# Another order of work in a two-layer hybrid decoder step: a head's keys convolution one head ahead, and other counts, banks and orders where one stage hands over to the next

## The chip, the cores and the metric

The kernel runs on one core of one Trainium2 chip. The metric is the device time of one execution in microseconds, as a median over several runs: 2789.54 us before, from three runs between 2787.52 and 2790.8 us.

## The reference, cut to what matters

One inference step of two layers, for 1024 prompt tokens and eight sample tokens that share the weights. Layer 0 has four gated-delta heads and four retention heads behind one input projection, layer 1 four mLSTM heads; behind each mixer stand an output projection and an MLP with a squared ReLU.

```python
proj = xn @ w_in                                   # q, k, v and gate of every head
conv_out = silu(causal_conv(qkv_a, buf, w_conv))   # four taps: the token and three before it
q_a = l2norm(q_a) * DK ** -0.5;  k_a = l2norm(k_a)

# gated delta rule, in chunks of c tokens
lower = einsum('ik,jk->ij', k * beta, k) * decay_strict
sol = triangular_solve(lower + I, concat([v * beta, k * beta * exp(g)]))    # u, w
qk = einsum('ik,jk->ij', q, k) * decay_causal
def step(s, xs):                                   # a scan over the chunks
    v_new = u_c - w_c @ s
    o = (q_c * exp(g)) @ s + qk_c @ v_new
    return s * exp(g_last) + k_dec.T @ v_new, o
o_a = rmsnorm(o_a, gdn_gain) * silu(g_a)

# retention: queries and keys rotated by position, a fixed decay for each head
o_b = rmsnorm(decayed_linear_attention(rope(q_b), rope(k_b), v_b), ret_gain) * silu(g_b)
h = h + concat([o_a, o_b]) @ w_out
h = h + squared_relu_mlp(rmsnorm(h))               # layer 1: the same with mLSTM heads
```

## The kernel before

All 1032 tokens are computed together, features on the 128 partitions and tokens along the free axis, in three thirds of 344. A weight tile is 128 x 1024 floats. SyncE loads it, and VectorE splits it into a rounded high part (line 804) and the rest (line 807); the activations are kept in two parts likewise, so that each product is three matmuls (high by high, high by low, low by high, line 351). A *step* is these three for one of the eight 128-row pieces of the contraction; a third of a tile is eight steps, a tile 24. Projections go to three PSUM banks, one for each third, which VectorE drains (line 851 for the heads' tiles, line 922 for the output projection's first part), counted in two semaphores (`proj_full`, `proj_drained`; line 859 adds the three that stand for a tile which has no projection of its own, `TAILS`). The other five PSUM banks (MB 0 to 4) serve the mixers: TensorE `claim`s one, which waits until its last reader, VectorE or ScalarE, is done with it, and `publish`es it.

The order on each engine is written out by hand. The mixers are generators: where a mixer yields a name, TensorE weaves in as many projection steps of the next head as a table gives for this name (`DELTA_FILL`, `RETENTION_FILL`, `RETENTION_LAST_FILL` and so on). VectorE and ScalarE run the same heads in their own order; at its own yields VectorE drains the thirds that TensorE's counts make due by then, and splits weights in between. A head has four tiles (gate, keys, queries, values); the last of them (`LATE`, one in layer 0, two in layer 1) is projected only after the head before it has ended.

A delta head, units 0 to 3 in `mixer_ab`:
- TensorE puts rows of cumulative decays into banks 1, 2, 4 and 3, 0 (lines 428 and 432). It sums the squares of the keys over the partitions (line 409), multiplies keys by keys (422), and turns blocks (419). A 128 x 128 triangular matrix for each of eight chunks is then inverted in seven levels (`LEVELS`), each a product on TensorE and a mask on VectorE, both in two halves of four chunks. A scan of eight chunks, the output's norm, and the sample tokens' outer products follow.
- ScalarE loads the sample states by DMA (line 1650), applies the newest tap of the convolution (1652 and 1654), computes the gate's Tanh (1664), the decays with Exp (1660, from banks 1 to 3), the keys' Tanh (1668) and Square (1674), two exponentials of banks 3 and 0 (1678), and reciprocal roots as a logarithm and an exponential (1586 and 1589). Tanh and the logarithm lie in different tables, and each change is a table load.
- VectorE applies the three older taps (966), the gate (962), SiLU (981) and the norm (1004), then the masks of the inversion. The values' third tap, the queries' SiLU and the queries' scale lie between levels 1 to 4 of the inversion.

VectorE's word that a result is there is a semaphore increment in `tell` (line 785), or hangs on the instruction (line 1074 is the last mask of the inversion's start, 1008 the masked products of the keys).

Retention, units 4 to 7: the gate, two rotations on VectorE (lines 1021 to 1023, ScalarE copies the halves), the scaled queries (line 1031), the turned keys scaled out of banks 0 and 1 (line 1040), products of queries and keys in banks 1 and 2, a scan. During the last retention head the output projection of layer 0 begins: `hand` is `out_start`, which makes the low parts of the finished heads' outputs for one third (line 906). `out_partial` computes four tiles of that projection without the last heads, into SBUF slots `PARTIAL`; `out_rest` adds the missing heads, in MB banks (line 668, taken out by VectorE in line 938), and the other four tiles. `mix_split` (line 904) makes the last heads' low parts. Layer 1 begins with a tile of gates, `rows_c`, which VectorE works out in rows, `rows_turned` turns, and VectorE copies out (`gate_cols`, line 1539).

## Time and profile before

| what | value |
| --- | --- |
| median of three runs | 2789.54 us |
| the profiled execution's own time | 2787.88 us |
| its span | 2785.9 us |
| TensorE busy | 2719.1 us (98%) |
| VectorE busy | 1550.8 us (56%) |
| ScalarE busy | 433.0 us (16%) |
| mean granted TensorE clock | 0.992 |

One execution was profiled on the chip. In its rows PE is TensorE, DVE VectorE, ACT ScalarE; `DVEq` and `ACTq` are the instruction queues of these engines (a semaphore increment, a DMA issue), L351 is line 351 of the kernel, and times are microseconds from the span's start unless marked ns. Matmuls are pipelined: one lasts 0.32 us where the next starts 0.16 later. The granted clock (PEclk) is a share of TensorE's full speed.

### The profile page before, as it was taken

The numbers are of one execution on the slowest core, as the hardware profiler recorded it, in microseconds if no ns is written. First come the engines' busy times: TensorE is split into PE (matmuls) and PEld (weight loads), VectorE is DVE, ScalarE is ACT, GpSimd is POOL, SyncE is SP. The second block draws the span as 40 slices with busy tenths as digits, with TensorE's granted clock in tenths as the row PEclk, the third lists the DMA queues.
The fourth block names the chain that finished last, engine by engine and source line by source line (L and its number), as shares of the span: only waits on it lengthen the run. The fifth ranks groups of instructions, "written<-read, shape, count | busy, mean of one in ns | idle before, by whom it ended". The sixth has DMA issues, their size and how long they took to land. (4 is left out here: it accounts for less than half of the span.)

```text
span 2785.9 us, 41603 instructions
## 1 busy us (share of the span) xinstructions
PE 2719.1 (98%) x17354; PEld 2644.0 (95%) x17354; DVE 1550.8 (56%) x2850; ACT 433.0 (16%) x894; POOL 0.2 (0%) x4
## 2 busy tenths in 40 slices
PE   8999999999899999999999999999999999999998
PEld 8888888899899999999999999999899999999998
DVE  8665765556676355364466535445675264462563
ACT  5451442222230000000001121223220000000001
POOL 0000000000000000000000000000000000000000
PEclk9999999999999999999999999999999999999999
DMA  3010011111211111111112112102311111111111
GB/s 139 16 40 17 31 47 39 52 60 60 100 41 47 53 46 46 46 46 49 48 49 92 61 38 71 68 27 77 116 40 52 46 46 46 46 46 53 46 61 61
DMA packets 44986, 150.94 MB, mean 54 GB/s; under 512 B 6024, under 2 KB 11016, under 8 KB 43792
## 3 DMA queue, kind: packets, MB, share of 16 engines
q1 hardware_dynamic: 33984, 115.42, 12.4%
q10 hardware_dynamic: 10832, 32.99, 3.2%
q8 instruction: 138, 2.26, 0.3%
q14 instruction: 32, 0.26, 0.0%
HBM read 130.32 MB, written 18.08 MB: 53 GB/s over the span
## 5 line engine op out<-in xcount | busy, mean ns | idle before, releaser
L351 PE MATMUL proj<-x_hi,w_hi 128*128 128x344 f32 x4572 | 1489.8, 326 | 18.2 <-DVEq L859 8.4
L351 PE MATMUL proj<-x_hi,w_lo 128*128 128x344 f32 x4572 | 1464.3, 320 | 0.0
L351 PE MATMUL proj<-x_lo,w_hi 128*128 128x344 f32 x4572 | 1463.7, 320 | 0.0
L351 PEld LDWEIGHTS proj<-x_hi,w_hi 128*128 128x128 f32 x4572 | 863.8, 189 | 33.6 <-issue 25.6
L351 PEld LDWEIGHTS proj<-x_lo,w_hi 128*128 128x128 f32 x4572 | 863.4, 189 | 1.7
L351 PEld LDWEIGHTS proj<-x_hi,w_lo 128*128 128x128 f32 x4572 | 863.3, 189 | 0.0
L1381 DVE TENSOR_TENSOR h<-h,proj 128x344 f32<-128x344 f32 x144 | 73.8, 512 | 372.3 <-PE proj L351 372.3
L807 DVE TENSOR_TENSOR w_lo<-w_raw,w_hi 128x1024 fp32r<-128x1024 f32 x195 | 239.0, 1226 | 7.9 <-DVE state L1147 0.7
L1366 DVE TENSOR_TENSOR mlp_t<-proj,rbc 128x344 f32<-128x344 f32 x192 | 99.0, 515 | 237.8 <-PE proj L351 224.1
L422 PE MATMUL bank<-s,s 128*128 128x128 f32 x1096 | 141.4, 279 | 14.8 <-DVE s L1040 4.5
L422 PEld LDWEIGHTS bank<-s,s 128*128 128x128 f32 x1096 | 129.3, 192 | 25.5 <-DVEq L785 8.9
L851 DVE TENSOR_TENSOR s<-proj,rbc 128x344 f32<-128x344 f32 x156 | 78.8, 513 | 118.2 <-PE proj L351 115.2
L804 DVE CAST w_hi<-w_raw 128x1024 fp32r<-128x1024 f32 x195 | 134.0, 687 | 4.3 <-DVE state L1147 1.2
L1596 ACT ACTIVATE ssq<-h 128x344 f32<-128x344 f32 x9 | 4.3, 481 | 635.6 <-DVE h L894 635.6
L1371 DVE TENSOR_TENSOR x_lo<-mlp_u,x_hi 128x344 fp32r<-128x344 f32 x192 | 99.4, 517 | 6.6
L1368 DVE SCALAR_TENSOR_TENSOR mlp_u<-mlp_t 128x344 f32<-128x344 f32 x192 | 99.3, 517 | 6.6
L1874 ACT ACTIVATE ssq<-h 128x344 f32<-128x344 f32 x3 | 1.4, 481 | 630.7 <-DVE h L1352 630.7
L1370 DVE CAST x_hi<-mlp_u 128x344 fp32r<-128x344 f32 x192 | 65.3, 340 | 6.5
L419 PE MATMUL bank<-consts,s 128*128 128x128 f32 x416 | 57.3, 277 | 6.2 <-DVEq L785 5.7
L419 PEld LDWEIGHTS bank<-consts,s 128*128 128x128 f32 x416 | 46.0, 141 | 13.7 <-DVEq L785 11.5
L1721 ACT ACTIVATE s<-bank 128x128 f32<-128x128 f32 x64 | 17.8, 278 | 258.5 <-PE bank L422 258.5
L966 DVE SCALAR_TENSOR_TENSOR s<-s,vec,s 128x1021 f32<-128x1021 f32 (+2 forms) x36 | 45.3, 1258 | 3.4 <-ACT s L1654 2.3
(323 smaller groups left out, 2021.8 us busy)
## 6 DMA issues: line engine op xcount, KB each, us to landing
w_raw<-w_all SPq DMA_DIRECT2D x204, 512.0 KB, 3.5
h<-x SPq DMA_DIRECT2D x8, 516.0 KB, 9.3
h<-x ACTq DMA_DIRECT2D x8, 516.0 KB, 6.9
h_spill<-h ACTq DMA_DIRECT2D x8, 516.0 KB, 2.6
h<-h_spill ACTq DMA_DIRECT2D x8, 516.0 KB, 5.6
y<-h SPq DMA_DIRECT2D x24, 172.0 KB, 1.9
sample_C<-state_c ACTq DMA_DIRECT2D x4, 1024.0 KB, 6.9
s_state_c<-sample_C ACTq DMA_DIRECT2D x4, 1024.0 KB
```

The costliest lines, as they stand in the source:

```text
L351: last = nc.tensor.matmul(PJ[:, tt, 0:TT], w[slot][:, k, :], x[:, k, tt * TT:(tt + 1) * TT], start=(at == 0 and j == 0), stop=(at == len(o ...
L419: per_chunk(b, reader, half, lambda o, c: nc.tensor.transpose(o, chunk(src, c), ident))
L422: return nc.tensor.matmul(o, l, r, start=start, stop=stop)
L804: nc.vector.tensor_copy(hi[:], src).then_inc(w_hi_done, 1)
L807: tt_(lo[:], src, hi[:].bitcast(F32), ALU.subtract).then_inc(w_split, 1)
L851: return tt_(third(dst, tt), ps, third(rbc, tt), ALU.mult)
L966: return stt(dst[:, sh:SEQ], src[:, 0:SEQ - sh], vcol(w + i), dst[:, sh:SEQ], ALU.mult, ALU.add)
L1366: drain(t, tt, lambda ps, tt: tt_(T_third[:], ps, third(rbc, tt), ALU.mult), g)
L1368: step(stt(U_third[:], T_third[:], 0.0, T_third[:], ALU.max, ALU.mult))
L1370: step(nc.vector.tensor_copy(hi, U_third[:]))
L1371: tt_(lo, U_third[:], hi.bitcast(F32), ALU.subtract).then_inc(x_ready, 1)
L1381: drain(t0 + 8 + c, tt, lambda ps, tt: tt_(hh, hh, ps, ALU.add), g)
```

## The change

- `thirds_at` counts thirds without the tail tiles, in place of `3 * t`; the two increments by 3 that stood for a tail tile go.
- In a delta head, the fill "start" has 14 steps and not 7; on TensorE the sums over partitions and the hidden rows now follow "start", the fills "keys conv" (10) and "keys gate" (4) follow these, and "keys norm" (8, was 11) follows the keys' products and turns.
- The keys' convolution of heads 1 to 3 is done at the end of the head before. The queries' SiLU and the values' taps stand ahead of the inversion. The queries' sums and scale are one level earlier, and so are the products of queries and keys.
- ScalarE does the queries' tap, the gate's Tanh, the keys' Tanh and the keys' Square ahead of the first decays, and the queries' Tanh ahead of the table's change; one pair of table loads in a head goes. The output's scale and the product with the gate stand ahead of "outer".
- Retention begins with the queries' rotation, its gate comes last, its products use banks 4 and 0 in place of 1 and 2, and the last retention head has other counts and makes the low parts of all three thirds ahead of the keys' rotation.
- `out_rest` takes all five MB banks in turn; `PARTIAL` of layer 0 is in another order.
- Layer 1 projects two tiles, turns the gate rows, and projects two more; VectorE's drains and splits beside the gate rows move with it. `mix_split` of the last mLSTM head goes inside that head.

```diff
-PARTIAL = ((3, 0, 1, 2), (2, 3, 4, 5))
+PARTIAL = ((0, 1, 3, 2), (2, 3, 4, 5))
...
-DELTA_FILL = {"start": 7, "keys conv": 10, "keys gate": 8, "keys norm": 11, "keys": 0, "invert": 1,
+DELTA_FILL = {"start": 14, "keys conv": 10, "keys gate": 4, "keys norm": 8, "keys": 0, "invert": 1,
               "level 0": 0, "level 1": 0, "block": 0, "turn": 0, "scan": 1, "state": 2, "residual": 1, "values": 1,
               "rows": 7, "output": 10, "outer": 11}
-RETENTION_FILL = {"gate": 5, "rope q": 10, "rope k": 10, "operands": 10, "scan": 8,
+RETENTION_FILL = {"rope q": 10, "late": 0, "late 2": 0, "rope k": 9, "gate": 6, "operands": 10, "scan": 8,
                   "state": 4, "rows": 7, "outer": 4, "output": 6}
-RETENTION_LAST_FILL = {**RETENTION_FILL, "rope k": 12, "state": 3, "output": 6}
+RETENTION_LAST_FILL = {**RETENTION_FILL, "rope q": 17, "late": 8, "late 2": 14, "rope k": 14, "gate": 4, "operands": 6,
+                       "scan": 4, "state": 2}
...
-MLSTM_LAST_FILL = {**MLSTM_FILL, "state": 4, "rows": 11, "sum": 8, "outer": 6, "output": 10}
+MLSTM_LAST_FILL = {**MLSTM_FILL, "state": 4, "rows": 10, "sum": 7, "outer": 5, "output": 10}
...
+def thirds_at(t):
+
+    return 3 * (t - sum(tail < t for tail in TAILS))
...
-    pe.wait_ge(proj_drained, 3 * t + tt - 2)
+    pe.wait_ge(proj_drained, thirds_at(t) + tt - 2)
...
         yield "start"
-        yield "keys conv"
-        yield "keys gate"
         pe.wait_ge(*n.awaited(act_to_pe))
         over_partitions(ones, s[12], "act", (1, 2, 4))
         for half, b in enumerate((3, 0)):
             claim(b, "act")
             rows_sum(MB[b][:], 0, slice(half * 512, half * 512 + 512), False)
             publish(hide_later(b), b)
-        yield "keys norm"
+        yield "keys conv"
+        yield "keys gate"
     else:
+        yield "rope q"
+        yield "late"
+        yield "late 2"
+        yield "rope k"
         yield "gate"
-        yield "rope q"
-        yield "rope k"
...
         turned((4, 3)[half], "act", k, half)
+    yield "keys norm"
     yield "keys"
...
-    if lv == 2:
+    if lv == 1:
         pe.wait_ge(*n.awaited(act_to_pe))
         over_partitions(ones, s[10], "act", (2, 4, 3))
-    if lv == 4:
+    if lv == 3:
         pe.wait_ge(*n.awaited(to_pe))
         for half in range(2):
             per_chunk((2, 4)[half], "dve", half, lambda o, c: mm(o, chunk(k, c), chunk(q, c)))
...
-    per_chunk(1 + half, "dve", half, lambda o, c: mm(o, chunk(k, c), chunk(q, c)))
+    per_chunk((4, 0)[half], "dve", half, lambda o, c: mm(o, chunk(k, c), chunk(q, c)))
...
-    pe.wait_ge(proj_drained, 3 * t0 + 3)
-    pe.sem_inc(proj_full, 3)
...
-    claim(tt, "dve")
+    b = next(banks)
+    claim(b, "dve")
     for k in range(kt):
         for j, (w, x) in enumerate(((thi, hi), (thi, lo), (tlo, hi))):
-            last = nc.tensor.matmul(MB[tt][:, 0:TT], w[:, k * 4 + n0, :],
...
-    if t + 1 in TAILS:
-
-        all_drained(t)
-        v.sem_inc(proj_drained, 3)
...
+    b = next(banks)
+    ps, part = take(b), third(s[c], tt)
+    tt_(part, part, ps[:, 0:TT], ALU.add).then_inc(*done(b))
...
-    def conv(x):
+    def conv(x, h=h):
         src, dst = s[x], s[4 + x]
         v.wait_ge(*n.awaited(to_dve))
         for i in range(3):
-            step(tap(x, i, src, dst))
-        earlier_rows(x, dst).then_inc(*n.made(to_act))
+            step(tap(x, i, src, dst, h))
+        earlier_rows(x, dst, h).then_inc(*n.made(to_act))
...
-    conv(1)
+    if h == 0:
+        conv(1)
+    n.awaited(to_dve)
+    gate()
+    silu(1).then_inc(*n.made(to_act))
     yield "start"
-    gate()
-    n.awaited(to_dve)
-    silu(1).then_inc(*n.made(to_act))
-    yield "keys conv"
     for i in range(3):
         step(tap(0, i, s[0], q))
     earlier_rows(0, q).then_inc(*n.made(to_act))
+    yield "keys conv"
+    all_drained(T_AB + 4 * unit + 3)
+    tell(to_act)
+    silu(0).then_inc(*n.made(to_act))
     yield "keys gate"
     v.wait_ge(*n.awaited(to_dve))
     tt_(k[:], k[:], s[12][:], ALU.mult).then_inc(*n.made(to_pe))
+    v.wait_ge(*n.awaited(to_dve))
+    for i in range(3):
+        step(tap(2, i, s[2], s[6]))
+    step(earlier_rows(2, s[6]))
     yield "keys norm"
     for half in range(2):
         ps = take(1 + half)
         tt_(chunk(LT, 4 * half, 4), ps[:], chunk(s[17], 4 * half, 4), ALU.mult).then_inc(*done(1 + half))
         tell(to_pe)
+    tell(to_act)
     yield "keys"
...
-    gate()
-    yield "gate"
...
         yield ("rope q", "rope k")[x]
-        if hand and x == 0:
-            hand(0)
+        if x == 0:
+            if hand:
+                hand(0)
+                hand(1)
+            yield "late"
+            if hand:
+                hand(2)
+            yield "late 2"
+    gate()
+    yield "gate"
     all_drained(T_AB + 4 * unit + 3)
...
-    if hand:
-        hand(1)
     yield "operands"
...
-    if hand:
-        hand(2)
     for half in range(2):
-        ps = take(1 + half)
+        ps = take((4, 0)[half])
...
-    all_drained(T_AB + 4 * unit + 3)
...
-    if lv == 1:
-        silu(0).then_inc(*n.made(to_act))
     if lv == 2:
-        step(tap(2, 1, s[2], s[6]))
-    if lv == 3:
         v.wait_ge(*n.awaited(to_dve))
         step(stt(q[:], q[:], QSCALE, s[10][:], ALU.mult, ALU.mult))
-    if lv == 4:
+    if lv == 3:
         for half in range(2):
...
-    if lv == 1:
-        v.wait_ge(*n.awaited(to_dve))
-        step(tap(2, 0, s[2], s[6]))
     if lv == 2:
-        step(tap(2, 2, s[2], s[6]))
-        earlier_rows(2, s[6]).then_inc(*n.made(to_act))
-    if lv == 3:
         tt_(s[10][:], q[:], s[7][:], ALU.mult).then_inc(*n.made(to_pe))
     if lv == 4:
         silu(2).then_inc(*n.made(to_pe))
...
+    gain = vcol(V_GDN if delta else V_RET)
+    if delta:
+        if h < HEADS - 1:
+            all_drained(T_AB + 4 * unit + 5)
+            tell(to_act)
+        v.wait_ge(*n.awaited(to_dve))
+        step(tt_(OT[:], OT[:], s[12][:], ALU.mult))
+        step(stt(MIX[:, unit, :], OT[:], gain, MIX[:, unit, :], ALU.mult, ALU.mult))
     yield "outer"
     for half in range(2):
...
-    gain = vcol(V_GDN if delta else V_RET)
+    if delta:
+        if h < HEADS - 1:
+            all_drained(T_AB + 4 * unit + 6)
+            tell(to_act)
+            conv(1, h + 1)
+        return
...
     for half in range(2):
+        if half and h == HEADS - 1:
+            mix_split(ops[1], 1, 0)
...
+                mix_split(ops[1], 1, 1)
+                mix_split(ops[1], 1, 2)
         yield "output"
-    if h == HEADS - 1:
-        for tt in range(2):
-            mix_split(ops[1], 1, tt)
...
-    all_drained(T_AB + 4 * u + 3 - LATE[0])
-    tell(to_act)
+    if u == 0 or u >= HEADS:
+        all_drained(T_AB + 4 * u + 3 - LATE[0])
+        tell(to_act)
     if u < 2 * HEADS - 1:
...
-    next(first)
+    for _ in range(3):
+        next(first)
...
-    for _ in first:
-        pass
+    for _ in range(3):
+        next(first)
     for half in range(2):
         ps = take(half)
         nc.vector.tensor_copy(gcol[:, 4 * half:4 * half + 4, HEADS:2 * HEADS], cut(ps[:, 0:400], 4)[:, :, 64:68])
         nc.vector.tensor_copy(gcol[:, 4 * half:4 * half + 4, 0:HEADS],
                               cut(ps[:, 0:400], 4)[:, :, 96:100]).then_inc(*done(half))
     tell(to_act)
+    for _ in first:
+        pass
...
-    newest_tap(1).then_inc(*n.made(to_dve))
+    if h == 0:
+        newest_tap(1).then_inc(*n.made(to_dve))
+    newest_tap(0).then_inc(*n.made(to_dve))
     act(s[16][:], s[3][:], ACT.Tanh, scale=0.5).then_inc(*n.made(to_dve))
-    newest_tap(0).then_inc(*n.made(to_dve))
-    decays(s[17], 1, 0)
     a.wait_ge(*n.awaited(to_act))
     act(s[12][:], s[5][:], ACT.Tanh).then_inc(*n.made(to_dve))
+    a.wait_ge(*n.awaited(to_act))
+    act(s[12][:], s[5][:], ACT.Square).then_inc(*n.made(act_to_pe))
+    decays(s[17], 1, 0)
     decays(s[17], 2, 1)
     ps = take(4)
     act(s[7][:, SEQ:TOK], ps[:, 0:NB], ACT.Exp)
     act(s[8][:, SEQ:TOK], ps[:, NB:2 * NB], ACT.Exp).then_inc(*done(4))
     a.wait_ge(*n.awaited(to_act))
-    act(s[12][:], s[5][:], ACT.Square).then_inc(*n.made(act_to_pe))
+    act(s[10][:], s[4][:], ACT.Tanh).then_inc(*n.made(to_dve))
     nc.scalar.preload_act_table_set(LNEXP)
     for half, b in enumerate((3, 0)):
         ps = take(b)
         act(chunk(s[7], 4 * half, 4), ps[:], ACT.Exp).then_inc(*done(b))
     rsqrt_of_banks(s[12], 1.0, to_dve, banks=(1, 2, 4))
+    a.wait_ge(*n.awaited(to_act))
+    newest_tap(2).then_inc(*n.made(to_dve))
+    a.wait_ge(*n.awaited(to_act))
+    act(s[10][:], s[4][:], ACT.Square).then_inc(*n.made(act_to_pe))
     decays(s[11], 3, 0)
...
-    a.wait_ge(*n.awaited(to_act))
-    act(s[10][:], s[4][:], ACT.Tanh).then_inc(*n.made(to_dve))
-    newest_tap(2).then_inc(*n.made(to_dve))
-    a.wait_ge(*n.awaited(to_act))
-    act(s[10][:], s[4][:], ACT.Square).then_inc(*n.made(act_to_pe))
-    nc.scalar.preload_act_table_set(LNEXP)
     rsqrt_of_banks(s[10], 1.0, to_dve, banks=(2, 4, 3))
...
-    act(s[16][:], s[3][:], ACT.Tanh, scale=0.5).then_inc(*n.made(to_dve))
     for x in range(2):
         rot = s[(12, 5)[x]]
         act(rot[0:64, :], s[x][64:128, :], ACT.Copy)
         act(rot[64:128, :], s[x][0:64, :], ACT.Copy).then_inc(*n.made(to_dve))
     if hand:
         hand()
+    act(s[16][:], s[3][:], ACT.Tanh, scale=0.5).then_inc(*n.made(to_dve))
     OT = s[4]
...
+    if delta and h < HEADS - 1:
+        a.wait_ge(*n.awaited(to_act))
+        newest_tap(1, h + 1).then_inc(*n.made(to_dve))
```

## Rows read from the trace of the kernel before

**Rows 1.** The page: busy time by engine, groups of instructions, and DMA issues.
```profile
PE 2719.1 (98%) x17354; PEld 2644.0 (95%) x17354; DVE 1550.8 (56%) x2850; ACT 433.0 (16%) x894; POOL 0.2 (0%) x4
...
L807 DVE TENSOR_TENSOR w_lo<-w_raw,w_hi 128x1024 fp32r<-128x1024 f32 x195 | 239.0, 1226 | 7.9 <-DVE state L1147 0.7
...
L851 DVE TENSOR_TENSOR s<-proj,rbc 128x344 f32<-128x344 f32 x156 | 78.8, 513 | 118.2 <-PE proj L351 115.2
L804 DVE CAST w_hi<-w_raw 128x1024 fp32r<-128x1024 f32 x195 | 134.0, 687 | 4.3 <-DVE state L1147 1.2
...
h_spill<-h ACTq DMA_DIRECT2D x8, 516.0 KB, 2.6
```

**Rows 2.** Waits of TensorE: line, line waited for: us in total, times, longest.
```profile
PE bank L374 <- DVE x_lo L1411: 9.2, 1, 9.2
PE proj L351 <- DVEq L859: 8.4, 1, 8.4
PE proj L351 <- DVE s L851: 6.1, 5, 2.3
PE bank L419 <- DVEq L785: 5.7, 20, 0.5
PE bank L422 <- DVEq L785: 5.1, 12, 0.6
PE bank L668 <- DVE s L938: 5.1, 6, 2.0
PE bank L422 <- DVE s L1040: 4.5, 4, 1.6
PE bank L422 <- DVE s L1074: 3.9, 4, 1.0
PE bank L422 <- ACT s L1586: 2.9, 4, 0.7
PE proj L351 <- DVE x_lo L904: 2.7, 1, 2.7
PE bank L428 <- DVE gate_cols L1539: 2.0, 1, 2.0
```

**Rows 3.** Timeline of ScalarE, the third head's front: start, duration, line, count.
```profile
277.65 0.34 ACTq L1618 DMA_DIRECT2D s_state_a<-s  x1
...
281.12 0.35 ACTq L1650 DMA_DIRECT2D s<-state_a  x1
...
281.63 1.15 ACT L1654 ACTIVATE s<-s,vec 128x1032 f32<-128x1032 f32 x1
282.80 1.28 ACT L1664 ACT_TABLE_LOAD   x1
284.09 1.07 ACT L1664 ACTIVATE s<-s 128x1032 f32<-128x1032 f32 x1
...
286.22 1.12 ACT L1660 ACTIVATE s<-bank,neg_g 128x128 f32<-128x128 f32 x4
...
292.06 1.09 ACT L1678 ACTIVATE s<-bank 128x512 f32<-128x512 f32 x2
```

**Rows 4.** Timeline of VectorE in the same stretch; in brackets the idle time before.
```profile
282.82 3.92 DVE L966 SCALAR_TENSOR_TENSOR s<-s,vec,s 128x1021 f32<-128x1021 f32 x3 [0.56 <-ACT s L1654]
...
288.41 1.23 DVE L981 SCALAR_TENSOR_TENSOR s<-s,s 128x1032 f32<-128x1032 f32 x1 [0.33 <-ACT s L1668]
...
300.05 0.69 DVE L1008 TENSOR_TENSOR s<-bank,s 128x512 f32<-128x512 f32 x1 [0.94 <-PE bank L422]
```

**Rows 5.** Timeline of TensorE: that head's front and inversion, and a retention head.
```profile
278.47 0.32 PE L351 MATMUL proj<-x_hi,w_hi 128*128 128x344 f32 x1
...
290.80 2.00 PE L409 MATMUL bank<-s,consts 128*128 128x344 f32 x6
...
304.57 4.08 PE L422 MATMUL bank<-s,s 128*128 128x128 f32 x32 [0.97 <-DVE s L1074]
...
309.18 1.27 PE L419 MATMUL bank<-consts,s 128*128 128x128 f32 x8 [0.54 <-DVEq L785]
...
320.78 2.05 PE L422 MATMUL bank<-s,s 128*128 128x128 f32 x16 [0.61 <-DVEq L785]
...
575.69 1.97 PE L419 MATMUL bank<-consts,s 128*128 128x128 f32 x16 [0.28 <-DVE s L1031]
```

**Rows 6.** The chain that ended last, its longest piece: start, duration, line, count.
```profile
2057.68 626.15 PE proj L351 x3984
```

**Rows 7.** Three stretches: us, TensorE busy (matmuls), granted clock, DMA share, GB/s.
```profile
507.60:511.00 3.40, 3.40 (x14) 0.50 0.01 2
703.70:709.00 5.30, 5.25 (x18) 0.50 0.01 5
1985.60:1992.40 6.80, 6.05 (x21) 0.50 0.48 149
```

**Rows 8.** Timeline of VectorE, front of the last retention head.
```profile
689.19 1.23 DVE L962 SCALAR_TENSOR_TENSOR mix<-s,s 128x1032 f32<-128x1032 f32 x1 [1.64 <-ACT s L1711]
691.44 1.23 DVE L1021 SCALAR_TENSOR_TENSOR s<-s,s 128x1032 f32<-128x1032 f32 x1 [1.02 <-ACT s L1715]
...
695.68 3.07 DVE L906 TENSOR_TENSOR x_lo<-mix,x_hi 128x344 fp32r<-128x344 f32 x7
```

More of the change, by code:

```diff
@@ L17 @@
 from contextlib import ExitStack, contextmanager
+import itertools
 import numpy as np
@@ L655, in out_rest @@
                 thi, tlo = tail_w[layer]
-                t, kt = t0 + 5, KTAIL[layer]
+                t, kt, banks = t0 + 5, KTAIL[layer], itertools.cycle(range(5))
                 split = [ready + 3 * (KC - kt) + kt * (tt + 1) for tt in range(NT)]
@@ L664, in out_rest @@
                     for tt in range(NT):
-                        claim(tt, "dve")
+                        b = next(banks)
+                        claim(b, "dve")
                         for k in range(kt):
                             for j, (w, x) in enumerate(((thi, hi), (thi, lo), (tlo, hi))):
-                                last = nc.tensor.matmul(MB[tt][:, 0:TT], w[:, k * 4 + n0, :],
+                                last = nc.tensor.matmul(MB[b][:, 0:TT], w[:, k * 4 + n0, :],
                                                         x[:, KC - kt + k, tt * TT:(tt + 1) * TT],
                                                         start=(k == 0 and j == 0), stop=(k == kt - 1 and j == 2))
-                        publish(last, tt)
+                        publish(last, b)
             def mlp(t0, X, Y, ready, hid, order, number):
@@ L695, in last_down @@
                         pe.wait_ge(w_split, t + 1)
-                        pe.wait_ge(proj_drained, 3 * t0 + turn - 2)
+                        pe.wait_ge(proj_drained, thirds_at(t0) + turn - 2)
                         for k in range(KC):
@@ L752, in _ @@
             tile_around(T_GC, w_slot(T_GC), XB, XR["xg2"], IN_TURN, 2)
-            for _ in projections(T_C, 6 - LATE[1], XB):
+            for _ in projections(T_C, 2, XB):
                 pass
             rows_turned(rows_c, 100)
+            for _ in projections(T_C + 2, 4 - LATE[1], XB):
+                pass
             pe.wait_ge(*n.awaited(to_pe))
@@ L925, in out_rest @@
             def out_rest(s, layer, t0, number, gain, X, loads):
-                t = t0 + 5
+                t, banks = t0 + 5, itertools.cycle(range(5))
                 before = None
@@ L936, in out_rest @@
                         else:
-                            ps, part = take(tt), third(s[c], tt)
-                            tt_(part, part, ps[:, 0:TT], ALU.add).then_inc(*done(tt))
+                            b = next(banks)
+                            ps, part = take(b), third(s[c], tt)
+                            tt_(part, part, ps[:, 0:TT], ALU.add).then_inc(*done(b))
                             n.settle()
@@ L962, in gate, with tap, earlier_rows @@
                     step(stt(MIX[:, unit, :], s[16][:], 1.0, s[3][:], ALU.add, ALU.mult))
[L964 removed]
+                def tap(x, i, src, dst, h=h):
                     w, sh = V_CONV + 4 * (x * HEADS + h), 3 - i
                     return stt(dst[:, sh:SEQ], src[:, 0:SEQ - sh], vcol(w + i), dst[:, sh:SEQ], ALU.mult, ALU.add)
[L968 removed]
+                def earlier_rows(x, dst, h=h):
                     at = V_HIST + 3 * (x * HEADS + h) * NB
                     return tt_(dst[:, SEQ:TOK], dst[:, SEQ:TOK], vec[:, at:at + NB], ALU.add)
[L972 removed]
+                def conv(x, h=h):
                     src, dst = s[x], s[4 + x]
@@ L1043, in mixer_ab @@
                         nc.vector.tensor_copy(chunk(s[17], 4 * half, 4), ps[:]).then_inc(*done(2 + half))
-                    if hand:
-                        hand(2)
                     for half in range(2):
-                        ps = take(1 + half)
+                        ps = take((4, 0)[half])
                         tt_(cut(chunk(s[13], 4 * half, 4), 4), cut(ps[:], 4), rep(s[8][:, h * P:(h + 1) * P], 4),
-                            ALU.mult).then_inc(*done(1 + half))
+                            ALU.mult).then_inc(*done((4, 0)[half]))
                 else:
@@ L1350, in last_down @@
                         hh = H[:, c, tt * TT:(tt + 1) * TT]
-                        v.wait_ge(proj_full, 3 * t0 + turn + 1)
+                        v.wait_ge(proj_full, thirds_at(t0) + turn + 1)
                         tt_(hh, hh, PJ[:, turn % NT, 0:TT], ALU.add).then_inc(proj_drained, 1)
```

22 lines of the change are left out of this document (10 added, 12 removed).

## The prediction

> **What bounds the kernel now.** I read the page's busy shares first: TensorE is busy for 2719.1 us [rows 1] of a span of 2785.9 us, so all that this change can move is the 66.8 us in which it stands still, and what new standing still it makes; the matmuls are the same before and after. Some 17 us of the 66.8 are the start (9.2 [rows 2]) and the end, which the change leaves alone. Then the waits of TensorE [rows 2]: each row is a line of matmuls, the line that it waited for, and the sum. The reader is to see three kinds: single waits at a handover (8.4, 2.7, 2.0, the largest two of the 6.1 us), retention's products that wait for a bank (4.5), and twenty-odd waits of 0.2 to 1 us inside the delta heads' inversion (5.7, 5.1, 3.9). Last the timelines of one delta head's front, engine by engine [rows 3 to 5], and the granted clock behind the long waits [rows 7].
>
> A step of fill is three matmuls: 626.15 us for 3984 [rows 6] is 0.157 each, 0.472 a step.
>
> **Part 1: the front of a delta head (slower).** I walk the third head, in the trace's own times. Its first fill matmul is at 278.47 [rows 5]. Before, 25 steps (fills 7, 10, 8) stand ahead of the sums over partitions, which begin at 290.80 [rows 5], just behind the keys' Square. After, 14 steps do: TensorE is there at 278.47 + 6.6 = 285.1. What must be done by then?
>
> ScalarE first. It issues the state's load when the stores of 277.65 have landed: 2.6 us, as for a block of this size [rows 1], so at 280.3; it was 281.12 [rows 3], where VectorE's word came later, and that is the upper end. Then, in the new order: issue 0.4, the queries' tap 1.25, the table load 1.28, the gate's Tanh 1.07, the keys' Tanh 1.0 [rows 3]: 285.3. The convolution is out of the way: 4.1 us on VectorE [rows 4] from 277.7. Gate and SiLU follow the Tanhs on VectorE, 1.23 each [rows 4]: 286.9. Square 1.07: 288.0. But the sums go to banks 1, 2 and 4, which still hold the decay rows; TensorE claims bank 1 only when ScalarE has emptied it, and the change puts both decays (1.12 each [rows 3]) behind the Square: bank 1 at 289.05, bank 2 a microsecond later. First idle time: 289.05 - 285.1 = 4.0, and 0.4 at bank 2. The sums end at 291.4.
>
> Next TensorE claims banks 3 and 0 for the hidden rows. ScalarE empties them with two exponentials, 1.09 for both [rows 3]; in the new order these stand behind the queries' Tanh, which needs three taps on VectorE: 286.9, a drain 0.5, taps 4.1: 291.4; Tanh 1.07, table load 1.28, half of the exponentials: 294.4. Second idle time 3.0.
>
> TensorE does its rows (1.0) and ten steps, to 300.1. VectorE is held at "keys conv" for the third third of the values' tile, which is the last of these ten: drain 0.5, the queries' SiLU 1.23, a weight cast 0.7 [rows 1], then the keys' norm 1.23: 303.9. TensorE has done four steps more by 302.0: third idle time 1.9.
>
> Products and turns of the keys take 2.9 and eight steps 3.8: 310.6. VectorE meanwhile has the values' taps (4.1), the other half of the weight split (1.23), a drain (0.5), and then the masked products and the first blocks of the inversion, which before took 304.6 - 300.05 = 4.5 from the first L1008 to the first product of level 1 [rows 4, 5]: 303.9 + 10.4 = 314.3. TensorE with its turns is there at 312.65: 1.65 idle. Level 1 begins at 314.3 where it began at 304.57: **9.8 us later**, at most 10.6 if the state's load stays at 281.12. The second and fourth head are alike; the first must also do the keys' convolution and one more tap in its front, and its second chain is 2.1 us longer: 11.9. Sum 3 x 9.8 + 11.9 = 41.3.
>
> The clock: an idle time of 2.25 us (rows 2, longest of L851) was followed by 3.4 us at 0.50, the level of 1.2 GHz, with 14 matmuls [rows 7], which cost 3.4 - 14 x 0.157 = 1.2; one of 8.4 us by 5.3 us with 18: 2.5. Idle times of 1.6 us were followed by none. Each front would have 7 us of idle time in two pieces; I take 1.2 a head, bounds 0 and 2.5: 4.8.
>
> ScalarE's loads: [rows 3] have the table load at 1.28 us, and the next activation starts 0.01 later (282.80 + 1.28, 284.09). The Trainium skill (ScalarE: Activation LUTs, What ACT_TABLE_LOAD costs) has 2.66 us for every switch, a drain of 1.38 included. By that the first wait would be 1.4 and the second 2.8 longer, some 11 us over four heads, and the two loads a head that the change takes out would be worth more; the row shows no such drain, so the sum goes by 1.28.
>
> **Part 2: the inversion (faster, little).** The queries' SiLU and the values' taps leave it. The waits of about 0.54 and 0.61 us a head that they cause go ([rows 5]; part of the L785 rows [rows 2]: 10.8 us in four heads, scan included). The scale of the queries moves a level ahead and keeps its 0.4, the bank that waits for the logarithm keeps its 0.7 [rows 2], the turns their 0.16. Gain 1.0 a head, 4.0 in all; at most 2.7 a head if every L785 wait went, 10.8; the wait for L1074 [rows 2] is in part 1 already. The output scale that moves ahead of "outer" fills time in which VectorE waited for thirds; the keys' convolution follows there and delays only a weight split that is due 24 steps later: nothing, and up to 4 us a head if that cover failed.
>
> **Part 3: retention and handovers (faster).**
> - Into retention: the wait of 2.25, its 1.2 of slow clock and 1.0 of L1040 go, since VectorE starts with the query rotation (three ops of 1.23 [rows 8]) and not with the gate. Late next: the scaled queries, for which TensorE comes 1.4 early, and 0.2 at a bank. Gain 2.85.
> - Retention's middle heads: the products go to banks 4 and 0, of which 4 is free: 2 x 1.64 of L1040, and 2 x 0.28 [rows 5] behind the scaled queries, as the gate leaves that chain. Gain 3.8.
> - The last retention head: TensorE stood 8.4 [rows 2] for VectorE's drains, behind seven low parts (3.07) and a rotation (3.7) [rows 8], and 2.5 of slow clock. After, two drains, and the low parts of all three thirds, come before the key rotation, and 53 steps of fill instead of 27 ahead of the gate (25 of them before the second stop). VectorE, from 689.19: rotation to 692.8, drains to 693.8, low parts to 703.4 with a drain between, a split and two drains to 706.3: TensorE, at 705.3, waits 0.5. Key rotation, a split, two drains, gate, scaled queries: 715.85, where TensorE with 63 steps is at 713.9: 2.0. Gain 8.4 + 0.2 + 2.5 - 2.5 = 8.6.
> - Both output projections: the L668 waits (5.1 in all [rows 2]: 3.5 and 1.6) go with five banks in turn; in layer 0 the sixth third still waits 1.15 for a split. With 1.2 of clock: 3.5 and 1.6.
> - Gates of layer 1: 2.2 of L851 becomes 1.25 (four drains and a split ahead of the gate rows), the 2.0 of L1539 [rows 2] goes and 1.2 of clock. Gain 4.1.
> - Last mLSTM head: the low parts of its last chunks come inside the head: 2.7 of L904 [rows 2] and 2.75 of clock (6.8 us, 21 matmuls, less 0.75 idle [rows 7]). Gain 5.4.
>
> Sum 29.8. Bounds: 20 if the last retention head, with two steps in place of three in its scan, waits for VectorE's splits and the clock doesn't come back; 34 if the new waits named are all hidden.
>
> **Sum.** The profiled execution took 2787.9 us (span 2785.9 and 2 around it), 1.7 under the runs' median of 2789.5. 41.3 + 4.8 - 4.0 - 29.8 = +12.3: **2800 us** (2802 against the median).
>
> **Rivals.**
> - *The sums don't wait for banks (faster).* If ScalarE had emptied banks 1 and 3 by the time, only the Square would be waited for: idle 2.9, ten steps done at 295.5, keys' norm at 299.2, level 1 at 309.6: 5.0 a head, 21.7 in all with the first, no slow clock. 21.7 - 4.0 - 29.8 = -12.1: 2776. For: the emptying is 1.1 us of work. Against: its place in ScalarE's order, behind a Tanh that waits for VectorE. It decides for faster from a front below 7 us a head. 0.19, with what would make the handovers give more.
> - *The inversion loses all its waits (no change).* 10.8 in place of 4.0, and no slow clock in the fronts: +0.7, 2789. For: the taps that cause the largest are gone. Against: the 0.16 waits stand in levels without extra work too. 0.14.
> - *The clock stays down (slower still).* Two idle times in each front and 2.5 a head, handovers 24: +23, 2811. For: [rows 7] has 5 and 7 us behind one idle time. Against: waits later in the front absorb a part. 0.16.
> - *A table switch takes twice the load (slower).* 1.38 more in the first chain and twice that in the second: +11, 2811. Against: the row with 0.01 between. 0.03; beside it stands the Trainium skill's figure above.
> - *The front is as it was (the change does not do what it says):* the waits would lie where they lay and only part 3 remain, 2758. The new order of the matmuls excludes it: 0.01.
>
> **Chances.** The forecast has 0.47, its own range 2792 to 2808. Slower by over 0.2% (5.6 us, about what can be told from no change): 0.45 of the forecast's, and the two slower rivals: 0.64. Within: 0.16 (0.14 and the forecast's low end). Faster: 0.20. The range reaches from half of the way to the faster rival, 2780, to 2815.
>
> **What would show it.** In the changed kernel: TensorE's waits get rows of 3 to 4 us, four times each, for ScalarE's decay (L1660's) and s7's exponentials (L1678's) and one near 2 us for the keys' norm; level 1 of the third head begins some 36 us behind the stores of the head before, and not 27. Clock rows of 0.50 at the fronts. The 8.4 us row and L1539, L904, L1040 gone. I am wrong if the sums over partitions follow the first 14 steps within 2 us, or if the last retention head still holds TensorE for 6 us.

## The result, and the profile after

The changed kernel takes **2800.14 us** (median of five runs, 2797.82 to 2803.96) against 2789.54 (five runs by now, 2787.52 to 2790.8): a ratio of 1.0041, 95% interval [1.0027, 1.0056]. That is slower by 0.4%, as forecast, and at the forecast's number; as a difference it is 10.6 us where +12.3 were forecast, which was counted from the profiled execution's 2787.9. The profiled execution took 2801.26 us, with a span of 2799.5, 13.6 more than before. The page:

```profile
PE 2719.5 (97%) x17354; PEld 2643.7 (94%) x17354; DVE 1552.1 (55%) x2850; ACT 422.9 (15%) x886; POOL 0.2 (0%) x4
```

TensorE has the same 17354 matmuls and, in sum, the same busy time as in [rows 1]; ScalarE has eight instructions and 10 us less. So the 13.6 us are, in sum, standing still, and the waits of TensorE say where it came and went (line, line waited for: us in total, times, longest). Line numbers are those of the changed kernel: 418 the sums over partitions, 437 the hidden rows, 431 products, 428 turns, 360 projection steps; 1685 the decays, 1706 s7's exponentials (the two of banks 3 and 0, which ScalarE writes to the buffer s7), 1017 the keys' norm, 1094 the last mask of the inversion's start, 797 `tell`, 930 and 863 drains, 1055 the scaled queries, 678 `out_rest`'s matmuls, which VectorE takes out in line 947.

```profile
PE bank L418 <- ACT s L1685: 17.2, 4, 5.2
...
PE bank L437 <- ACT s L1706: 7.6, 4, 2.9
PE bank L431 <- DVE s L1017: 7.5, 4, 1.9
PE bank L431 <- DVE s L1094: 6.2, 4, 1.6
PE bank L428 <- DVEq L797: 5.3, 20, 0.7
PE bank L431 <- DVEq L797: 4.0, 10, 0.9
PE proj L360 <- DVE s L930: 3.4, 3, 2.7
...
PE bank L428 <- DVE s L1055: 2.3, 2, 1.5
...
PE bank L678 <- DVE s L947: 1.0, 1, 1.0
```

Three rows are new, four times each, 32.3 us in all: the three waits of a delta head's front. The largest row of [rows 2] that is not the start, 8.4, is gone, and so are L1040, L904 and L1539; L668's 5.1 is 1.0 (now L678). L1055's 2.3 stands where L1031 had 0.6.

The third head's front on TensorE (start, duration; in brackets the idle time and what ended it):

```profile
311.72 3.44 PE L418 MATMUL bank<-s,consts 128*128 128x344 f32 x6 [4.21 <-ACT s L1685]
316.96 0.50 PE L437 MATMUL bank<-row_parts,row_pick 100*128 100x512 f32 x1 [1.80 <-ACT s L1706]
...
328.23 3.68 PE L431 MATMUL bank<-s 128*128 128x128 f32 x16 [1.88 <-DVE s L1017]
...
339.70 1.51 PE L431 MATMUL bank<-s,s 128*128 128x128 f32 x9 [1.33 <-DVE s L1094]
```

ScalarE in the same stretch, as in [rows 3] (1643 stores, 1675 the state's load, 1691 the gate's Tanh, 1693 the keys' Tanh, 1695 their Square, 1702 the queries' Tanh):

```profile
299.90 0.34 ACTq L1643 DMA_DIRECT2D s_state_a<-s  x1
...
302.88 0.35 ACTq L1675 DMA_DIRECT2D s<-state_a  x1
...
304.55 1.28 ACT L1691 ACT_TABLE_LOAD   x1
305.84 1.07 ACT L1691 ACTIVATE s<-s 128x1032 f32<-128x1032 f32 x1
306.81 1.05 ACT L1693 ACTIVATE s<-s 128x1032 f32<-128x1032 f32 x1
309.48 1.06 ACT L1695 ACTIVATE s<-s 128x1032 f32<-128x1032 f32 x1 [1.61 <-DVE s L990]
310.45 2.16 ACT L1685 ACTIVATE s<-bank,neg_g 128x128 f32<-128x128 f32 x8
...
313.93 1.06 ACT L1702 ACTIVATE s<-s 128x1032 f32<-128x1032 f32 x1 [1.19 <-DVE s L979]
...
316.31 1.09 ACT L1706 ACTIVATE s<-bank 128x512 f32<-128x512 f32 x2
```

And VectorE, as in [rows 4] (990 SiLU, 975 the queries' older taps):

```profile
308.21 1.23 DVE L990 SCALAR_TENSOR_TENSOR s<-s,s 128x1032 f32<-128x1032 f32 x1
...
309.79 3.91 DVE L975 SCALAR_TENSOR_TENSOR s<-s,vec,s 128x1021 f32<-128x1021 f32 x3
...
319.91 0.52 DVE L863 TENSOR_TENSOR s<-proj,rbc 128x344 f32<-128x344 f32 x1 [6.01 <-PE proj L360]
...
326.95 1.23 DVE L1017 TENSOR_TENSOR s<-s,s 128x1032 f32<-128x1032 f32 x1
```

The reader is to see that the cause of each wait is the one before it in somebody's queue. The Square (L1695) ends at 310.54, and the sums start at 311.72, when the decays behind it have emptied the first bank. The queries' Tanh (L1702) waits for VectorE's taps, and the hidden rows at 316.96 wait for what stands behind that Tanh. The keys' norm (L1017) waits behind a drain of TensorE's ten steps, which stand behind the hidden rows.

By stages, each as its change in the two profiled executions against the terms of the prediction. "Front" is from a head's first decay row (the first `row_parts` matmul) to the inversion's level 1: before 28.33, 28.51, 27.80 and 27.81 us, after 40.10, 40.41, 40.68 and 39.34. From there to the next head it is 80.35 before and 79.2 after. The later stages end where the scan of the first and of the third retention head first multiplies by the state, with layer 0's last tail matmul (L668, L678), with the second mLSTM head's first rows, and with layer 1's last tail matmul.

| stage | predicted, us | measured, us |
| --- | --- | --- |
| four fronts, with the clock | +46.1 | +48.1 |
| inversion to the next head, four times | -4.0 | -4.6 |
| into retention | -2.9 | -3.2 |
| retention's middle heads | -3.8 | -5.0 |
| last retention head and first output projection | -12.1 | -15.5 |
| gates of layer 1 | -4.1 | -6.1 |
| last mLSTM head and second output projection | -7.0 | -1.0 |
| start and end | 0 | +0.9 |
| sum | +12.2 | +13.6 |

### The profile page after: what moved, and what is told of

Same layout as the page of the kernel before. It is cut to its first block, busy times and chain, and to the rows that moved or that the text cites. A ratio compares the mean times of both kernels' runs of the same rounds, so it can differ in the third digit from the quotient of the medians.

```text
span 2799.5 us, 41598 instructions
## 1 busy us (share of the span) xinstructions
PE 2719.5 (97%) x17354; PEld 2643.7 (94%) x17354; DVE 1552.1 (55%) x2850; ACT 422.9 (15%) x886; POOL 0.2 (0%) x4
## 4 chain that ended last, share of the span: by engine, by line
PE 79%; DVE 4%; issue 1%; ACT 0%; ACTq 0%; DMA 0%; DVEq 0%
PE proj L360 68%; PE bank L431 5%; PE proj L711 3%; PE bank L428 1%; PE bank L678 1%; DVE w_lo L819 0%; PE bank L418 0%; DVE x_lo L914 0%; DVE w_hi L816 0%; PE bank L651 0%; DVE s L863 0%; DVE s L1038 0%; DVE s L1039 0%; DVE s L1037 0%; DVE s L930 0%
## 5 line engine op out<-in xcount | busy, mean ns | idle before, releaser
L360 PEld LDWEIGHTS proj<-x_hi,w_hi 128*128 128x128 f32 x4572 | 862.6, 189 | 20.5 <-issue 12.1
L418 PE MATMUL bank<-s,consts 128*128 128x344 f32 x96 | 36.0, 516 | 17.4 <-ACT s L1685 17.2
```

What stands on the lines that cost most here:

```text
L360: last = nc.tensor.matmul(PJ[:, tt, 0:TT], w[slot][:, k, :], x[:, k, tt * TT:(tt + 1) * TT], start=(at == 0 and j == 0), stop=(at == len(o ...
```

## The experiments

Each kernel was timed beside the kernel before on the same chip; ratios are to those runs (before then: 2787.85, 2788.45 and 2787.55 us in the three groups e1 to e4, e5 to e8, e9 and e10). Beside the change it took 2789.54, so a difference between runs of two groups is good to about 2 us. The questions: are the two parts independent; is a front slow because of ScalarE's banks, because of the counts, or because VectorE has more to do in it; and what remains to be had.

### e1 and e2: each part alone

e1 has the delta heads of before, with the rest as changed; in the diff against the changed kernel its core is

```diff
-DELTA_FILL = {"start": 14, "keys conv": 10, "keys gate": 4, "keys norm": 8,
+DELTA_FILL = {"start": 7, "keys conv": 10, "keys gate": 8, "keys norm": 11,
...
-                if u == 0 or u >= HEADS:
-                    all_drained(T_AB + 4 * u + 3 - LATE[0])
-                    tell(to_act)
+                all_drained(T_AB + 4 * u + 3 - LATE[0])
+                tell(to_act)
```

and the orders of before in `mixer_ab` on all three engines; e2 is the reverse.

> The change without its part on delta heads: these keep the order and the counts of before; retention, both output projections, the gates of layer 1 and the last mLSTM head are as changed. If the two parts are independent, as the prediction's sum has it, the time is before less what the changed kernel's trace shows for the rest: it was 45 us late at the end of the delta heads (three heads of 10.6 to 11.8 us and a fourth taken as alike, after 0.9 at the start) and 13.6 late at the end, so 31 less, 2758 us (2753 to 2763). If instead the handovers gained only because delta heads had left TensorE's work elsewhere, the gain is smaller, about the 19 to 20 us of the lower bound: 2770.

> The change's part on delta heads alone; all the rest as before. Independent parts: 2789.5 + 45 = 2834 us (2828 to 2840), the period of a delta head 119.5 us where it was 108.7. If the parts hide each other: clearly under 2828.

Measured: e1 2757.73 us, ratio 0.9895 [0.9880, 0.9911]; e2 2829.75, ratio 1.0145 [1.0130, 1.0161]. Against 2787.85 that is -30.1 and +41.9; the sum is +11.8, and the whole change gave +10.6. Within the intervals (some 4 us to either side of each) the parts are independent, and the prediction's two halves (-29.8; 41.3 + 4.8 - 4.0 = +42.1) stand on their own. Of e1's 30.1 us not all is waiting: TensorE's busy time, with the same 17354 matmuls, falls from 2719.1 to 2708.2 us, and the stretches at a granted clock of 0.50 before the kernel's end from six to three. e2 came out 4 us under the number expected and inside its range.

### e3: the counts

```diff
-DELTA_FILL = {"start": 14, "keys conv": 10, "keys gate": 4, "keys norm": 8,
+DELTA_FILL = {"start": 28, "keys conv": 0, "keys gate": 0, "keys norm": 8,
```

> The changed kernel with one line of counts: start 28, keys conv 0, keys gate 0, keys norm 8 (36 steps as in the changed kernel). Theory: the fronts lose time because the sums stand behind 14 steps and not 25; with 28 in front the wait for the decays' emptying goes (the sums would be reached at 313.9 in the third head where the bank is ready at 311.7), about 2 us stay for s7's exponentials and 3 for the keys' norm, and level 1 begins some 8 us earlier: 32 us less in four heads, 2768 us, with up to 5 less for the clock (2760 to 2775). Rival: VectorE's work in front of the inversion (values' taps and the queries' SiLU, 5.3 us a head) sets level 1 whatever the counts: the waits move to the inversion's first product, and the time stays within 10 us of 2800.

Measured: 2791.19 us, ratio 1.0015 [1.0006, 1.0024]: 9 us better than the change and not 32. The front of its third head is 37.04 us and not 40.68. TensorE's waits in it:

```profile
PE bank L437 <- ACT s L1706: 16.1, 4, 4.0
...
PE bank L431 <- DVE s L1017: 8.4, 4, 2.1
PE bank L431 <- DVE s L1094: 5.6, 4, 1.4
```

The wait for the decays is gone, as expected, but the second wait grew from 1.8 to 4.0. VectorE's timeline has the reason:

```profile
303.27 1.23 DVE L990 SCALAR_TENSOR_TENSOR s<-s,s 128x1032 f32<-128x1032 f32 x1
304.42 0.93 DVE L863 TENSOR_TENSOR s<-proj,rbc 128x344 f32<-128x344 f32 x2
307.32 0.52 DVE L863 TENSOR_TENSOR s<-proj,rbc 128x344 f32<-128x344 f32 x1 [1.97 <-PE proj L360]
307.76 3.91 DVE L975 SCALAR_TENSOR_TENSOR s<-s,vec,s 128x1021 f32<-128x1021 f32 x3
```

A count does two things: it gives TensorE steps, and it makes VectorE drain what these steps complete before it goes on. With 28 steps at "start" all three thirds of a tile are due there, and the queries' taps wait 1.97 us for the third; the Tanh, the table load and s7's exponentials follow them. My walk left this out. The second wait's 16.1 us, where the theory kept 2 a head, is 8 of the 23 us by which it was missed; the rest is not taken apart here. The rival named a wrong cause for a right number: the wait ahead of level 1 (L1094), which it had growing, is 5.6 and was 6.2 (see also e6, e7).

### e4 and e5: ScalarE's order

e4 moves s7's exponentials ahead of the queries' Tanh; e5 moves the decays to the top of the head as well.

```diff
                     act(s[12][:], s[5][:], ACT.Tanh).then_inc(*n.made(to_dve))
+                    for half, b in enumerate((3, 0)):
+                        ps = take(b)
+                        act(chunk(s[7], 4 * half, 4), ps[:], ACT.Exp).then_inc(*done(b))
                     a.wait_ge(*n.awaited(to_act))
                     act(s[12][:], s[5][:], ACT.Square).then_inc(*n.made(act_to_pe))
...
                 a.wait_ge(*n.awaited(to_act))
+                if delta:
+                    decays(s[17], 1, 0)
+                    decays(s[17], 2, 1)
```

> The changed kernel, with s7's two exponentials (banks 3 and 0) moved on ScalarE from behind the queries' Tanh to behind the keys' Tanh, where ScalarE was idle for 1.61 us. Theory: the second wait of each front (1.46, 1.46, 1.80 and 2.87 us, 7.6 in all) goes and nothing takes its place, since the third third of the values' tile, the queries' SiLU and the keys' norm all hang on the ten steps behind it: 2800 - 7.6 = 2792.5 us (2789 to 2795). Rival: VectorE is held by the queries' Tanh and the rsqrt behind it anyway, and the wait for the keys' norm grows by the same: 2800.

> The changed kernel with s7's exponentials early as in e4, and the decays of banks 1 and 2 with the two exponentials of bank 4 moved to the top of a head on ScalarE, where it waits for the stores before it loads the state. The changed kernel's waits name the decays (L1685) for 17.2 us in four fronts. Theory: of that only the microsecond between the end of the keys' Square and the emptied bank belongs to the banks (Square ends at 310.45, the sums start at 311.72 in the third head), the rest is the chain of the two Tanhs, gate, SiLU and Square; with 0.25 lost by the state's load, the first wait falls by some 0.8 a head, 3 in all: 2792.0 (as e4) - 3 = 2789 us (2786 to 2791). Rival: the emptying holds the sums for the whole of the 17.2 us: 2775.

Measured: e4 2792.02 us, ratio 1.0013 [1.0004, 1.0022], which is 8 less than the change and what was expected; its row for s7's exponentials (7.6) is gone from TensorE's waits and no other grew. e5 2788.13 us, ratio 0.9997 [0.9988, 1.0006], 4 less than e4. The first wait is still there, under another name, in e5:

```profile
PE bank L418 <- ACT s L1704: 12.8, 4, 5.9
```

L1704 is the Square there. So of the 17.2 us that the changed kernel's row puts down to the decays, 4.4 were theirs (the times agree with 4, but between two groups); the rest is the chain Tanh, gate, Tanh, SiLU, Square, which TensorE reaches too early with 14 steps. A wait's row names what came last, not what it was worth. Moving the exponentials cost no table load: in e4 they run between the keys' Tanh and its Square without one.

### e6: order and counts together

```diff
-DELTA_FILL = {"start": 14, "keys conv": 10, "keys gate": 4, "keys norm": 8,
+DELTA_FILL = {"start": 21, "keys conv": 3, "keys gate": 8, "keys norm": 4,
```

on e5.

> As e5, with the counts start 21, keys conv 3, keys gate 8, keys norm 4 (36 steps in all, as in the changed kernel): TensorE reaches the sums when the Square is done, VectorE has to wait for two thirds only before the queries' taps, and the third comes three steps behind the hidden rows. Theory (the fronts lose by what stands in front of what in the queues): first and second wait go, 1.9 us stay for the keys' norm, and the first product of the inversion waits for VectorE's values' taps, weight split and masks; level 1 begins 9.3 us earlier than in the changed kernel: 2763 us (2758 to 2770), a few us over the kernel with the delta heads of before. Rival: the work that VectorE has in front of the inversion sets its begin: as with start 28, a few us only: 2780 to 2787.

Measured: 2772.91 us, ratio 0.9942 [0.9928, 0.9955]: 27 less than the change where 37 were expected, so the fronts do lose by the order of the queues, but the number was missed. What is left in TensorE's waits in e6:

```profile
PE bank L431 <- DVE s L1017: 7.2, 4, 1.8
...
PE bank L431 <- DVE s L1094: 5.0, 4, 2.0
```

First and second wait are gone. The fronts are 34.48, 31.54, 31.52 and 30.33 us, 32.7 less than the change's in all: the first had been counted as if it were like the others (it gains 5.6: its waits fall from 11.3 to 3.5, as far as in the others, but its matmuls take 2.2 longer, with two stretches at a granted clock of 0.50 in it), and behind level 1 the second and third head lost 1.4 and 1.6 us (80.56 and 80.71 to the next head where the change has 79.2). In the third head a clock of 0.50, the level of 1.2 GHz, begins at 318.75 us, right behind the wait of 1.96 that ends at 317.85. The fronts of heads 2 to 4 are still 2.5 to 3.7 us longer than those of before, the first 6.2.

### e7: the values' taps back in the inversion

```diff
                     v.wait_ge(*n.awaited(to_dve))
-                    for i in range(3):
-                        step(tap(2, i, s[2], s[6]))
-                    step(earlier_rows(2, s[6]))
...
+                        if lv == 1:
+                            step(tap(2, 0, s[2], s[6]))
                         if lv == 2:
+                            step(tap(2, 2, s[2], s[6]))
+                            earlier_rows(2, s[6]).then_inc(*n.made(to_act))
```

(tap 1 ahead of the queries' scale in level 2.)

> The changed kernel with the values' three taps (4.1 us of VectorE a head) put back between levels 1 and 2 of the inversion. Theory: in front they are hidden, since VectorE idles for 1.25 us behind them for the last third of a tile and TensorE's first product of the inversion waits 1.3 to 1.6 us only; back in the inversion they bring waits of 0.54 and 0.61 with them: 2800 - 6 + 4 = 2798 us (2794 to 2801). Rival: the added 4.1 us in front are what lengthens it: 2800 - 16 = 2784.

Measured: 2814.13 us, ratio 1.0086 [1.0072, 1.0100]: slower by 14 than the change, where neither theory had more than 2801. Its waits:

```profile
PE bank L428 <- DVEq L797: 9.4, 20, 1.7
...
PE bank L431 <- DVEq L797: 6.3, 14, 0.9
PE bank L431 <- DVE s L1134: 5.4, 4, 1.4
PE bank L431 <- DVE s L1090: 4.9, 4, 1.2
```

The last row, the wait ahead of level 1 (L1094 in the change), fell by 1.3 us in all four heads together: 4.1 us of taps in the front were hidden but for 0.3 a head. The four fronts did not get shorter, 162.1 us against 160.5 (a single front is no measure: the same delta heads have fronts of 37.8 to 44.1 us in e2). In the inversion the taps cost 11.8 us of waits (9.4 + 6.3 + 5.4 against 5.3 + 4.0). Two taps now share level 2 with the queries' scale and with its product with s7 (L1134), which before the change had level 3; that this is why they cost more than the 4 us expected is argued, not shown. From level 1 to the next head takes 82.4 us where the change has 79.2; four times 3.2 is 12.8 of the 14.

### e8 to e10: what remains

e8 is e1 with the counts of before in the last mLSTM head, and two thirds' low parts behind its last fill. In the changed kernel VectorE had them ahead of a drain:

```profile
1996.07 1.28 DVE L1349 SCALAR_TENSOR_TENSOR mix<-mix,bank 128x512 f32<-128x512 f32 x2 [2.44 <-PE bank L651]
1998.09 2.04 DVE L912 SCALAR_TENSOR_TENSOR x_lo<-mix,vec,x_hi 128x344 fp32r<-128x344 f32 x4 [0.74 <-ACT x_hi L1661]
2000.04 0.51 DVE L930 COPY s<-proj 128x344 f32<-128x344 f32 x1
```

TensorE waited 2.7 us for this L930. In e9 and e10 some steps of a delta head move behind the keys' products.

```diff
                         if half:
                             tell(to_act)
-                            mix_split(ops[1], 1, 1)
-                            mix_split(ops[1], 1, 2)
                     yield "output"
+                if h == HEADS - 1:
+                    mix_split(ops[1], 1, 1)
+                    mix_split(ops[1], 1, 2)
```

e9, against e8:

```diff
-DELTA_FILL = {"start": 7, "keys conv": 10, "keys gate": 8, "keys norm": 11, "keys": 0, "invert": 1,
+DELTA_FILL = {"start": 7, "keys conv": 10, "keys gate": 8, "keys norm": 8, "keys": 3, "invert": 1,
```

e10, against e8, with the new place on VectorE too:

```diff
-DELTA_FILL = {"start": 7, "keys conv": 10, "keys gate": 8, "keys norm": 11, "keys": 0, "invert": 1,
+DELTA_FILL = {"start": 7, "keys conv": 10, "keys gate": 8, "keys norm": 8, "keys": 0, "invert": 0, "turned": 5,
...
                         turned(1 + half, "dve", LT, half)
+                    yield "turned"
```

> As e1 (delta heads of before, handovers as changed), with the last mLSTM head's counts of before (rows 11, sum 8, outer 6) and the low parts of its second and third third behind its last fill, not ahead of it. In e1 TensorE stood 2.7 us for a drain that had these four low parts (2.04 us) in front of it, and 0.4 for the sample's outer product. Theory: about 1.1 stay for a weight split and two drains: 2757.7 - 2.0 = 2755.7 us (2753 to 2757.5). Rival: the wait moves to the low parts, as before the change (2.7 for L904): 2757 to 2761.

> As e8, but in a delta head three of the eleven steps of "keys norm" stand behind the keys' products and turns (keys norm 8, keys 3). In e8 TensorE stands 0.96 us a head for the last mask of the inversion's start (L1085), and VectorE idles 1.69 for the products before. Theory: the products come 1.4 us earlier, but VectorE's first masks of the inversion wait for turned blocks that still come behind these three steps, so only about half of the 0.96 goes: 2754.9 - 2 = 2753 us (2751 to 2755). Rival: all of the four 0.96 go: 2751.

> As e8, but three of the eleven steps of "keys norm" and the two of "invert" stand as five behind the turned blocks of the inversion's start (a new place, "turned"). Theory: TensorE has these 2.4 us of work exactly where it waited for VectorE's masks, and the masks start 1.5 us earlier: the four waits of 0.96 go, 2754.9 - 3.9 = 2751 us (2749 to 2753). Rival: VectorE takes a weight split and a drain ahead of the masks, so that they start no earlier, and the wait stays: 2754 to 2755.

Measured: e8 2754.87 us, ratio 0.9874 [0.9859, 0.9889]; its longest wait for the drain is 1.3. e9 2752.03, ratio 0.9878 [0.9861, 0.9894]. e10 **2750.38**, ratio 0.9865 [0.9849, 0.9882]. The intervals of these three overlap, and by its ratio e9 is no faster than e8, so the steps between them are told by the waits rather than by the times. The wait ahead of level 1 (L1085 there) is, in e8 and then in e9:

```profile
PE bank L431 <- DVE s L1085: 3.9, 4, 1.0
```

```profile
PE bank L431 <- DVE s L1085: 2.2, 4, 0.5
```

and in e10 there is none. Filling goes where the wait is, and the half that e9 keeps is the turned blocks which still came behind its three steps: VectorE idles 1.02 us for them in its third head. All three beat both kernels.

## Why the prediction was right, step by step

The mechanism is the forecast's: the three waits came where the walk had them, and the handovers gave what they were to give. That the number fits to 2 us is in part luck, since terms of the handovers missed by up to 6 us and cancelled.

**The fronts** (41.3 and 4.8 for the clock; measured 48.1 together). Head by head 13.1, 11.0, 11.0 and 11.0 were forecast, and 11.8, 11.9, 12.9 and 11.5 came: the 2.1 us that the first head was to wait longer did not show, its second wait is 1.5 as in the second head. Of the 48.1 us, 34.4 are waits (39.8 in the four fronts after 5.5); 13.7 lie in the matmuls, 164 a front before and after, in which the seven stretches at 0.50 fall. Slow matmuls can take the place of a wait, so this is no measure of what the clock added; the third head shows that 1.2 was too little there.

In the third head, shifted by the stores' place (277.65 [rows 3], 299.90 after), the walk had the sums at 311.3 and they came at 311.72; the hidden rows at 316.65 (316.96); the keys' norm was to end at 326.15 and ended at 328.18; level 1 at 336.55, and it came at 339.70. Most of the 3 us at the end is the clock. Three stretches at 0.50 lie in this front (us, TensorE busy with its matmuls, granted clock, DMA share, GB/s):

```profile
311.30:314.70 3.40, 2.98 (x5) 0.50 0.00 0
318.10:321.50 3.40, 3.40 (x14) 0.50 0.02 5
328.30:331.70 3.40, 3.40 (x16) 0.50 0.00 0
```

The first is absorbed by the wait that ends at 316.96. The second costs 3.4 - 14 x 0.157 = 1.2, the 16 products of the third 3.68 in place of 1.95, as e8's trace has them: 1.7. Together 2.9, where the waits leave no room for them; 1.2 was too little here. The four waits of the second head, 5.2, 1.5, 1.9 and 1.6, stand against my 4.4, 3.0, 1.9 and 1.65: the first two were divided wrongly and sum to 6.7 against 7.4, since ScalarE ends the second at a time of its own.

ScalarE's load takes 1.28 in the changed kernel too, and the Tanh starts 0.01 behind it (304.55, 305.84). The Trainium skill (ScalarE: Activation LUTs, What ACT_TABLE_LOAD costs) has 2.66 us for a switch, with a drain of 1.38; no run here shows the drain, and the rival built on it is out.

**The inversion** (4.0; measured 4.6 from level 1 to the next head). The waits of 0.54, 0.61 and 0.39 became one of 0.7 (longest of L797), which e7 confirms from the other side; the rival in which all waits go did not come.

**Handovers** (29.8; measured 30.1 in e1). Right in sum, wrong in terms that cancelled. Three gave more. The last retention head with its projection gave 15.5 where 12.1 were forecast: TensorE waits 0.32, 0.81 and 1.02 there, not 0.5, 2.0 and 1.15, which is 1.5; and the stretch at 0.50 in the output projection, for which I had 1.2, had cost 2.9 and is gone:

```profile
777.30:784.00 6.70, 5.86 (x19) 5.42 (x20) 6.46 (x15) 3.05 (x8) 0.00 (x0) 0.50 0.07 27
```

(In this row of the kernel before, the first pair is TensorE: 5.86 us for 19 matmuls, which take 3.0 at 0.157 each.) The gates gave 6.1 and not 4.1 for the same reason: 2.7 are waits, as forecast but for 0.2, and 3.4 lie in the matmuls, 26 of which had run at 0.50 behind L1539's wait; I had 1.2 for these. The middle heads gave 2.5 each, of which 1.9 are waits; the rest is not taken apart.

The last mLSTM head gave 1.0 where 7.0 were forecast: I followed the low parts into the head and did not ask what is queued behind them on VectorE. That was the drain of L930, 2.7 us of TensorE, and smaller counts ahead of it left two waits of 0.4 and 0.9; e8 takes the 2.7 down to 1.3. The 2.75 of slow clock did not all come back either, as two stretches remain, each 3.4 - 14 x 0.157 = 1.2 us:

```profile
1983.80:1987.20 3.40, 3.40 (x14) 0.50 0.64 236
2000.90:2004.30 3.40, 3.40 (x14) 0.50 0.95 334
```

In e1, with the same code there, only one such stretch, and no wait of 0.9, the stage gained 3.6.

**What was to show it.** Rows of 3 to 4 us, four times, for the decays and for s7's exponentials, and one near 2 for the keys' norm: 17.2 over four, 7.6 over four, 7.5 over four, so that the second was half of what was named. The faster rival, in which the sums don't wait for banks, has its answer in e5: with the banks empty they still wait 12.8 us for the Square, about the 2.9 a head that the rival itself had, but the four fronts are 30.5 us longer than before and not 21.7, and the kernel takes 2788 us and not 2776.

## What to carry to other kernels

Where TensorE is 97% busy and the order is written out, an edit is worth what its waits are worth, and what the slow clock behind them costs: walk each engine's queue from one fixed event, and ask of every instruction that is moved what stands behind it on its own engine. A count of fill steps is also an order to the engine that drains them, so it can delay what it was meant to cover. Judge a change that has several parts with each part alone: this one hid 30 us of gain behind 42 of loss.

## What the runs showed of the hardware that was not expected

What a stretch of slow clock costs depends on what waits for its steps. The changed kernel has seven stretches at a granted clock of 0.50 in its four delta heads, and a mean clock of 0.991; e8, whose fronts have no wait over 1.1, has three and 0.996. The count varies from execution to execution: with the same delta heads as e8 the kernel before has one there and e1 two. In the third front of the change the stretch ahead of a wait that ScalarE ends at a time of its own cost nothing, and the two whose steps VectorE was waiting for cost 1.2 and 1.7 us.
